# Key staging, transposes and a norm moved in the attention part, paired weight blocks at the MLP entries

**Trace summary.** One profiled execution on the slowest core, in us unless ns is written; L12 is line 12 of the kernel. 1 busy time (PEld: TensorE's weight loads), 2 busy tenths in 40 slices (PEclk: granted clock), 3 DMA queues, 4 the chain that ended last, 5 costly groups with the idle time before them and its releaser, 6 DMA issues.

```text
span 1342.3 us, 21996 instructions; the slowest of 8 cores (1334.5 to 1342.3 us)
## 1 busy us (share of the span) xinstructions
PE 1230.5 (92%) x7570; PEld 643.5 (48%) x7570; DVE 738.1 (55%) x1257; ACT 551.9 (41%) x829; POOL 154.9 (12%) x248
## 2 busy tenths in 40 slices
PE   2678789999999999997999999998999999999997
PEld 1234367654444444443455656555444444444445
DVE  3356233347566556663575546373664666655646
ACT  1477789846311221112464645454562111121133
POOL 3144100000000000000003232323000000000000
PEclk9978989999999999998999999999999999999998
DMA  9941823503551444556311313223234331331104
GB/s 175 231 84 32 142 48 64 94 3 70 123 94 33 67 71 83 87 102 103 55 32 21 91 41 71 67 46 75 51 64 85 73 63 33 62 62 33 32 16 173
DMA packets 20700, 99.19 MB, mean 74 GB/s; under 512 B 3184, under 2 KB 6256, under 8 KB 10992
## 3 DMA queue, kind: packets, MB, share of 16 engines
q0 software_dynamic: 11696, 75.01, 32.2%
q1 hardware_dynamic: 8896, 22.77, 5.0%
HBM read 161.24 MB, written 11.53 MB: 129 GB/s over the span
## 4 chain that ended last, share of the span: by engine, by line
PE 78%; DVE 7%; DMA 6%; ACT 5%; issue 4%; POOL 0%; DVEq 0%; ACTq 0%; SPq 0%; POOLq 0%
PE ps L296 77%; DMA xT<-xin 2%; ACT arena L307 2%; DVE tmr L311 2%; DVE arena L311 2%; DMA wsl<-wqkv 2%; PE ps L299 1%; DMA nkT<-arena 1%; ACT hT L307 1%; DVE xT L320 1%; DMA wsl<-w 1%; DVE rsr L311 1%; ACT rsr L307 1%; DVE arena L320 1%; DVE smallt L826 0%
## 5 line engine op out<-in xcount | busy, mean ns | idle before, releaser
L296 PE MATMUL ps<-hT,wsl 128*128 128x512 bf16 x2544 | 578.8, 382 | 14.9 <-ACT hT L307 7.0
L307 ACT ACTIVATE arena<-ps 128x512 f32<-128x512 f32 (+1 forms) x328 | 249.3, 772 | 484.9 <-PE ps L296 462.4
L296 PE MATMUL ps<-arena,wsl 128*128 128x512 bf16 (+1 forms) x1920 | 408.4, 369 | 8.3 <-DMA wsl<-w 4.8
L296 PEld LDWEIGHTS ps<-hT,wsl 128*128 128x128 bf16 x2544 | 247.7, 98 | 306.8 <-issue 29.0
L320 DVE SCALAR_TENSOR_TENSOR xT<-ps,modT,xT 128x512 f32<-128x512 f32 (+1 forms) x392 | 284.4, 737 | 103.4 <-PE ps L296 81.2
L296 PEld LDWEIGHTS ps<-arena,wsl 128*128 128x128 bf16 x1920 | 184.5, 99 | 203.5 <-issue 14.2
L311 DVE TENSOR_TENSOR arena<-arena 128x512 bf16<-128x512 f32 x192 | 132.7, 692 | 206.3 <-ACT arena L307 204.4
L296 PE MATMUL ps<-arena 128*128 128x129 bf16 (+2 forms) x1296 | 145.3, 260 | 19.8 <-ACT arena L307 8.9
L296 PEld LDWEIGHTS ps<-arena 128*128 128x128 bf16 x1296 | 94.9, 99 | 51.9 <-issue 27.5
L296 PE MATMUL ps<-scT,wsl 128*128 128x2 bf16 x768 | 99.6, 165 | 19.8 <-DMA wsl<-w_mod 17.4
L307 ACT ACTIVATE hT<-xT 128x512 bf16<-128x512 f32 (+1 forms) x98 | 56.3, 589 | 91.4 <-DVE xT L320 81.2
(11 more groups left out here) (92 smaller groups left out, 663.3 us busy)
## 6 DMA issues: line engine op xcount, KB each, us to landing
wsl<-w POOLq DMA_DIRECT2D x32, 1024.0 KB, 9.8
wsl<-w_mod POOLq DMA_DIRECT2D x24, 1024.0 KB, 10.6
wsl<-wr POOLq DMA_DIRECT2D x8, 1024.0 KB, 9.7
xT<-xin SPq DMA_DIRECT2D x3, 2048.0 KB, 19.6
yT<-xT SPq DMA_DIRECT2D x8, 512.0 KB, 3.3
wsl<-wqkv POOLq DMA_DIRECT2D x3, 1024.0 KB, 24.5
ns<-rsr SPq DMA_DIRECT2D x11, 256.0 KB, 4.9
wsl<-wo POOLq DMA_DIRECT2D x2, 1024.0 KB, 9.7
```

Source lines behind the costliest of these rows:

```text
L296: return S.op("pe", lambda: nc.tensor.matmul(out, lhsT, rhs, start=start, stop=stop), r, w, inc)
L307: return S.op("act", lambda: nc.scalar.activation(out=out, in_=in_, func=func, **kw), r, w)
```

**Timings so far.**

| what | us |
|---|---|
| median of three runs | 1350.31 |
| the three runs | 1350.31, 1475.27, 1347.38 |
| the profiled execution's own time | 1343.92 |
| its span, slowest core (range of cores 1334.5 to 1342.3) | 1342.3 |
| TensorE busy in the span | 1230.5 (92%) |
| VectorE, ScalarE, GpSimd busy | 738.1, 551.9, 154.9 |

**Reference program.**

```python
def adaln_params(cond, w, b):
    m = (jax.nn.silu(cond) @ w + b)[:, None, :]
    return jnp.split(m, 6, axis=-1)          # shift1, scale1, gate1, shift2, scale2, gate2

def modulate(h, shift, scale):
    return h * (1.0 + scale) + shift

def sq_relu_mlp(h, w1, w2):
    return jnp.square(jax.nn.relu(h @ w1)) @ w2

# per layer, for context (mc) and latent (ms) tokens alike
hs = modulate(rms_norm(xs, norm_g[i, 0]), ms[0], ms[1])
qs, ks_, vs = attn_qkv(hs, attn_w_qkv[j], attn_q_norm[j], attn_k_norm[j], True)   # layer 0
new_k.append(kp); new_v.append(vp)
os_ = block_attention(qs, k_all, v_all) @ attn_w_o[j]
# layer 1: os_ = (silu(g) * group_norm(retention(q, k, v))) @ w_o
xs = xs + ms[2] * os_
hs = modulate(rms_norm(xs, norm_g[i, 1]), ms[3], ms[4])
xs = xs + ms[5] * sq_relu_mlp(hs, mlp_w1[i], mlp_w2[i])
```

**Patch.** The normalised context keys, staged in 32 bits before they are stored, go to a spare rotary buffer and a piece of the mask tile and not to the probability memory. The third norm's last two width pieces move one projection step later. For an attention item that is followed by a short pair, the transposes come one step after the products, not two. At each MLP entry the first two w1 blocks are worked together: both blocks' tiles 0 and 1 first, then tile 2 of both, with the first two extras started among those groups. The later extras are taken one position earlier each. The queue of tiny products is drained after the entry in the second MLP alone. The scaling of the first half of the retention's output weights is issued four positions earlier.

```diff
--- before.py
+++ after.py
@@ -680,9 +680,8 @@
                         stt(A["qT"][:, hd, sl], ps[:, bk, :], qknt[:, gcol:gcol + 1], rq, ALU.mult, ALU.mult,
                             [b_ps[bk], b_const] + rqb, [A["b_qT"][hd][2]])
                     else:
-                        bP = A["b_P"]
-                        kn32 = A["P"][:, hd * 1024:(hd + 1) * 1024].bitcast(F32)
-                        ub = [bP[2 * hd], bP[2 * hd + 1]]
+                        kn32, kb_ = (maskt[:].rearrange("p a n -> p (a n)")[:, 1024:1536], b_early[2]) if hd else A["t1_ring"].items[2]
+                        ub = [kb_]
                         stt(kn32, ps[:, bk, :], qknt[:, 1:2], rq, ALU.mult, ALU.mult, [b_ps[bk], b_const] + rqb, ub)
                         cp("act", A["kT"][:, hd, 1536:2048], kn32, ub, [A["b_kT"][hd][3]])
                         S.dma("sp", o_nkT[hd], kn32, reads=ub, chan=A["b_scr"][hd])
@@ -744,6 +743,8 @@
             if i == 12 and short:
                 items.append(short.pop(0))
         assert not short
+        for it, nxt in zip(items, items[1:]):
+            it["soon"] = "pair" in nxt
         s_ring = Ring([0, 2])
         acc_ring = Ring([4, 5, 6])
         micro = []
@@ -826,7 +827,7 @@
                         S.op("dve", lambda ov=ov, rc=rc: nc.vector.reciprocal(rc, ov[:, :, 128]), [b_ps[ob]], [b_small[su]])
                         tt(A["qn"][:, oi, a * 256:(a + 1) * 256].rearrange("p (c n) -> p c n", c=2), ov[:, :, 0:128],
                            rc.unsqueeze(2).broadcast_to([128, 2, 128]), ALU.mult, [b_ps[ob], b_small[su]], [A["b_on"][oi][a]])
-                        late.append((pos[0], F_part(it, a)))
+                        late.append((pos[0] + (1 if it.get("soon") else 2), F_part(it, a)))
             return f
 
         def F_part(it, a):
@@ -848,7 +849,7 @@
 
         def F_due(n):
             def f():
-                while late and (n == 0 or late[0][0] + 2 <= n):
+                while late and (n == 0 or late[0][0] <= n):
                     late.pop(0)[1]()
             return f
         A["on_ring"] = Ring(range(2))
@@ -902,30 +903,55 @@
         def w1_step(g):
             blk = wblk(d_w1[l, g])
 
+            def start():
+                ensure(blk)
+                units[g] = [M["h1_ring"].next() for _ in range(3)]
+
+            def grp(oc, t):
+                bk = bank_ring.next()
+                sv = v8(wsl[:, blk.slot, :])
+                for kc in range(8):
+                    mm(ps[:, bk, :], sv[:, kc, oc * 128:(oc + 1) * 128], hT[:, kc, tsl(t)], kc == 0, kc == 7, [blk.buf, b_hT[kc][t]], [b_ps[bk]],
+                       inc=(kc == 7))
+                    if tiny_q and kc < 7:
+                        tiny_q.pop(0)()
+                r = M["rt_ring"].next()
+                u = units[g][t]
+                act(M["rt"][:, r, :], ps[:, bk, :], AF.Relu, [b_ps[bk]], [M["b_rt"][r]])
+                tt(M["h1"][:, u, oc, :], M["rt"][:, r, :], M["rt"][:, r, :], ALU.mult, [M["b_rt"][r]], [M["b_h1"][u]])
+
             def f():
-                us = [M["h1_ring"].next() for _ in range(3)]
-                units[g] = us
-
-                def ev(oc, t, bk):
-                    r = M["rt_ring"].next()
-                    act(M["rt"][:, r, :], ps[:, bk, :], AF.Relu, [b_ps[bk]], [M["b_rt"][r]])
-                    tt(M["h1"][:, us[t], oc, :], M["rt"][:, r, :], M["rt"][:, r, :], ALU.mult, [M["b_rt"][r]], [M["b_h1"][us[t]]])
-                if g > 0:
-                    proj_ws(blk, 4, 8, v8, lambda kc, t: hT[:, kc, tsl(t)], lambda kc, t: [b_hT[kc][t]], ev)
-                    return
-                ensure(blk)
-                sv = v8(wsl[:, blk.slot, :])
-
-                def grp(oc, t):
-                    bk = bank_ring.next()
-                    for kc in range(8):
-                        mm(ps[:, bk, :], sv[:, kc, oc * 128:(oc + 1) * 128], hT[:, kc, tsl(t)], kc == 0, kc == 7, [blk.buf, b_hT[kc][t]], [b_ps[bk]],
-                           inc=(kc == 7))
-                    ev(oc, t, bk)
-                for p_ in mix([lambda oc=oc, t=t: grp(oc, t) for t in range(3) for oc in range(4)], head_tail, 0):
+                start()
+                for oc in range(4):
+                    for t in range(3):
+                        grp(oc, t)
+                release(blk)
+            f.start = start; f.grp = grp; f.release = lambda: release(blk)
+            return blk, f
+
+        def w1_entry():
+            fs = [w1_step(g)[1] for g in range(2)]
+
+            def f():
+                seq = []
+                for ts_ in ((0, 1), (2,)):
+                    for g in range(2):
+                        for t in ts_:
+                            for oc in range(4):
+                                def one(g=g, t=t, oc=oc):
+                                    if t == 0 and oc == 0:
+                                        fs[g].start()
+                                    fs[g].grp(oc, t)
+                                seq.append(one)
+                        if ts_ == (2,):
+                            seq.append(fs[g].release)
+                seq = mix(seq, head_tail, 1)
+                seq[22:22] = ents[1]
+                seq[17:17] = ents[0]
+                for p_ in seq:
                     p_()
-                release(blk)
-            return blk, f
+            ents = [emits(ex.pop(0)) if ex else [] for _ in range(2)]
+            return f
 
         def w2_step(g):
             blk = wblk(d_w2[l, g])
@@ -955,19 +981,17 @@
         def pop_extra():
             if ex:
                 grp_ = ex.pop(0)
-                for e_ in (grp_ if isinstance(grp_, list) else [grp_]):
-                    if callable(e_):
-                        steps.append(e_)
-                    else:
-                        steps.append(mod_blk(e_[0], e_[1], spread=True))
-        steps.append(w1_step(0)[1]); pop_extra(); pop_extra()
-        steps.append(w1_step(1)[1])
-        steps.append(drain)
+                steps.extend(emits(grp_))
+
+        def emits(grp_):
+            return [e_ if callable(e_) else mod_blk(e_[0], e_[1], spread=True) for e_ in (grp_ if isinstance(grp_, list) else [grp_])]
+        steps.append(w1_entry())
+        if l == 1:
+            steps.append(drain)
         for g in range(6):
             steps.append(w2_step(g)[1])
             steps.append(w1_step(g + 2)[1])
-            if g >= 1:
-                pop_extra()
+            pop_extra()
         while ex:
             pop_extra()
         steps.append(drain)
@@ -1317,7 +1341,7 @@
         T0 = 96.0
         items.append((T0 - 1.2, 1, lambda: bank_ring.__setattr__("items", list(range(4)))))
         items.append((T0 - 0.4, 1, give_slot))
-        items.append((T0 - 1.0, 1, prep(0))); items.append((T0 - 0.5, 1, prep(1)))
+        items.append((T0 - 5.0, 1, prep(0))); items.append((T0 - 0.5, 1, prep(1)))
         x = T0 - 1.0
         for g in groups:
             x += 1.0 if g.__name__ == "grp" else 0.01
@@ -1445,6 +1469,9 @@
             NX[b_ + 4] = [n0_sq(t, (6, 7), ("act",)), n0_stat(t)]
         NX[b_ + 5] = [n0_xr(t, (0, 1, 2), ("dve",)), n0_md(t, (0, 1, 2), True), n0_xr(t, (3, 4, 5), ("dve",)), n0_md(t, (3, 4, 5), True),
                       n0_xr(t, (6, 7), ("dve",)), n0_md(t, (6, 7), True)]
+    NX[19] = NX[18][4:]
+    NX[18] = NX[18][:4]
+
     def rebank():
         A["main_ring"].items = [4, 5, 6]
         A["aux_ring"].items = [7]
```

**Forecast.** TensorE, 92% busy, was taken to bound the kernel. Terms 5.9 + 3.5 + 1 + 7 + 2 + 4 = 23 us, plus 3 for the clock, less about 5, gave 21 us off 1349: 1328 us, range 1317 to 1342.

**Effect.** The edit saved 2.3% of the run time.

The kernel after took 1317.56 us, the median of four runs (1316.51 to 1318.72). The ratio to the kernel before is 0.977, with a 95% interval of 0.9751 to 0.979: 2.3% faster, about 31 us. (One run of the kernel before, 1475.27 us, was disturbed on part of the chip and is left out of the ratio.) The profiled execution took 1317.65 us, its slowest core 1316.1 us, against 1343.92 and 1342.3 us before. The profiled execution of before lies 3.5 to 6.4 us under the other three times that count for that kernel (1347.38, 1347.98 and 1350.31 us), so the two traces differ by 26 us and the timed runs by 31.

A forecast was written before the change was run, and what follows sets the result against it.

The forecast's parts named there:

- 3 us for the clock: Whole kernel: the clock is granted low for some microseconds after several of the removed stalls; perhaps 3 us more gain.
- 5 us for new waits: Whole kernel: about 5 us taken off the summed gain for new waits and partial successes.
- The extras' position: Last blocks of the first MLP: the 4.8 us weight-block wait and 2.4 us modulation-bank wait should go, -7 us.
- The key staging: Attention: ScalarE's 6.0 us wait for the key store goes with staging elsewhere, about -5.9 us for TensorE.
- The earlier transposes: Attention, before short items: most of 7.2 us in eight copy waits goes, 16 new waits of 0.3 to 0.4, -1 net.
- The third norm's split: Before attention's rotation product: VectorE reaches that product earlier, up to -3.5 us.
- The scaling of the output weights: First output block: scaling it earlier halves a 3.5 us wait, about -2 us.
- The paired blocks: Both MLP entries: 16 groups, not 8, before the third token tile hide 2.2 and 1.9 us, about -4 us.
- The feared shortage of slots: MLP entries and after: second-matrix blocks late by 10 us each; with transposes costing 0.8 us each, about 1360 us.

**Why the forecast was right in direction and mechanism, and too small by a third.**

**The main cause.** The kernel became 2.3% faster (ratio 0.977, 0.9751 to 0.979), and the largest part comes from one line: the modulation blocks ("extras") of the first MLP are taken one position earlier, so that none stands directly ahead of the last stage, the last two w2 blocks. With that alone on the kernel before, the ratio was 0.9919 (0.9903 to 0.9936), 10.9 us saved. With all of the change except that, the ratio was 0.986 instead of 0.977 (1326.11 us instead of 1317.56). Before, two modulation matrices were multiplied with nothing beside them, TensorE stood 2.44 us between them, and then 4.82 us for a w2 block whose load had been issued at 626.95 us because the modulation blocks had held its slot. The rest of the gain comes from five more places where a stop was removed or shortened: the key store in attention (8.3 us alone), the two MLP entries (7.4 us), and the norm and the output weights (5.0 us). Most of them gave back slow products behind the stop besides the stop itself.

**Where the forecast fell short as a whole.** It was 1328 us, 21 us under 1349: 23 us of removed waits, plus 3 us for the clock, less 5 us for new waits. It gave 0.22 to "faster by over 2%", which came, and 0.76 to "within 2%"; the measured time lies 0.6 us inside the end of its range of 1317 to 1342, so the range held by a hair. The two traces show 16.3 us less waiting and 9.5 us less busy time for the same 7570 products, and the timed runs a gain of 31 us. The waits came out near the 18 us left after the deduction (18.2 behind the first 110 us, which nothing in the change touches). The undersized term is the one for the clock: 3 us were allowed, and the 9.5 us are mostly that; about 1.2 us of them are tiny modulation products that had stood bare. Five more of the 31 us are not in the traces at all, because the profiled execution of before was that much faster than its other runs. The estimate of 3 us had no row behind it. One could have been worked out: the windows of the kernel before showed a clock of 0.79 at 156 to 172 us, 0.89 at 112 to 142 and 0.93 at 900 to 946, each at a stop that the change removes or shortens. (The first of them stays low after the change, 0.79 to 0.89 by core, with waits of up to 1.8 us left there.) At half clock eight 128x512 products take 3.62 us for 1.89 (those behind the stop at 122 us start 0.42 to 0.43 us apart, for 0.2175), so each slow microsecond of work costs half of itself. Here the mean clock of 0.981 on two levels, full and half, means that 3.8% of the span, an estimated 51 us, was at half; 0.991 after means some 24 us. Half of the difference is 13 us, an upper bound, since TensorE also stood still in part of that time; the busy time of the six complete cores fell by 11 us in the median.

By the Trainium skill, page "TensorE: Matmul & The Clock Gate", Part 1, a product of this size starts every 215.7 ns at 2.4 GHz and every 426.7 ns at 1.2 GHz, and "the default state is throttled, and activity releases the throttle". By both, the trace agrees: 96 in a row start 215.8 ns apart (393.43 to 414.15 us, the start of the group behind them), those behind the stop at 122 us 0.42 to 0.43 us, and in the 4.82 us stop the granted clock was 0.50.

**The extras' position was valued at 7 us and gave 9.8 in its stretch** (10.9 by the timed ratio, 8.6 to 13.0). The sum took only the two waits, 4.8 and 2.4 us. It left out the 31 products after the stop that ran at 263 instead of 217.5 ns, 1.4 us, and 1.2 us by which the tiny products took longer bare than slipped in (2.8 against 1.6).

**The key staging was valued at 5.9 us and gave 8.3.** With it alone the ratio was 0.9938 (0.9923 to 0.9953). ScalarE's wait for the store of the keys went as forecast, TensorE's waits for ScalarE there fell by the 5.9 us (10.1 to 4.2), and the clock in the 20 us around it rose from 0.74 to 0.91. Here too the size of the wait was right and the slow time behind it was missing.

**The earlier transposes were valued at 1 us net and gave nothing.** Alone they had a ratio of 1.0008 (0.9998 to 1.0018). The mechanism was right: eight waits for VectorE's copy, 7.2 us, went, and 16 new waits for VectorE's division came. These averaged 0.44 us, not the estimated 0.3 to 0.4, so they came to 7.1 us and took all of it back.

**The third norm's split was valued at up to 3.5 us and gave 0.5 to 1.4 by core.** The forecast let the whole wait before the rotation product go, but six of eight products of the norm stay in VectorE's order before it, and 2.34 of the 3.53 us stay. The step that failed was to count the wait and not the work that still stands in front of it.

**The scaling of the output weights was valued at 2 us and gave 3.3.** With it and the norm's split alone (5.0 us saved in all), the retention stretch fell from 303.2 to 299.9 us and the waits for the scaled weights from 3.5 to 1.5 us; the rest fits the clock behind them, which rose from 0.93 to 1.00 over the same 46 us.

**The paired blocks were valued at 4 us and gave 7.4.** With them alone the ratio was 0.9945 (0.9929 to 0.9961); each entry now takes 65.5 us to its third w1 block, for 68.0 and 69.4. The sum held only the waits, 2.2 and 1.9 us. Before, on most cores 27 products behind the second entry's wait took 7.81 us, where 27 at full clock take 5.9, so the stop cost about twice its length; on one core, and on four of six at the first entry, the clock stayed full and the paired blocks save 2.2 to 2.5 us each. The two stretches add to 6.4 us, inside the interval of the timed saving (5.2 to 9.6). The feared shortage of slots, by which the kernel would have become slower at about 1360 us, did not appear: no trace of the new order has a wait for a weight block at an entry.

**The deduction of 5 us for new waits** was right only for the transposes and the norm, where terms of the sum failed. The remaining parts, timed alone, gave more than their waits, and the five add up to the whole, 2.27 against 2.3 per cent, so nothing noticeable was lost between them.

**What to carry to other kernels.**

Where an engine stops in the midst of dense work, price the stop and what follows it: the slow products behind it are in the rows, as the time of the next group divided by its count against the same group elsewhere. Look at what is issued bare just ahead of the last stage: bare instead of slipped in, 64 tiny products took 1.2 us more of work here, but the wait for their bank and the slots that their operands held cost 2.4 and 4.8 us. A wait that is moved from one copy to one division is not removed: compare the end of the new predecessor with the start of the new consumer before counting the gain.

**What the runs showed of the hardware that was not expected.**

- After 4.82 us without a product the next 31 took 263 ns each, where 217.5 is usual; the granted clock was 0.50 in the stop itself and 0.72 in the 5 us after it. With stops of some 2 to 6 us removed or shortened at six places, the busy time for the same products fell by 9.5 us, 0.8%.
- The same stop did not cost every core the same. Behind a stop of 2.22 us one core made 25 products in 5.69 us and another 27 in 7.80; behind 1.94 us, 25 in 5.69 and 27 in 7.81. Before the 2.22 us stop both cores had a granted clock of 1.00 (322 to 344 us and 320 to 341 us); what decides between them no run here shows.
- Stops of 0.5 us did not do this: with 18 waits of up to 0.52 us for VectorE's division between 172 and 278 us, the kernel after shows a granted clock of 1.00 from 165 to 278 us.
- Moving weight traffic changed the transfers little: in the median the MLP's weight blocks took 9.8 us to land before and 10.0 after, the modulation blocks 10.6 and 11.3.
